# Where the low parts of weight slabs are made, and when: a change to the start and to the mixing stage of a one-core encoder block

**Profile.** How to read it: one execution, slowest core, us unless ns; L and a number is a source line. 1 busy time by engine, 2 the same in 40 slices (tenths; PEclk the granted TensorE clock), 3 DMA queues, 4 the chain that set the end, 5 groups by cost and what they waited for, 6 DMA issues and landing times.

```text
span 2569.5 us, 32990 instructions
## 1 busy us (share of the span) xinstructions
PE 2104.4 (82%) x11222; PEld 1504.7 (59%) x11222; DVE 1349.8 (53%) x2197; ACT 784.5 (31%) x1048; POOL 1409.7 (55%) x882
## 2 busy tenths in 40 slices
PE   3999999999699999997288879876777777777776
PEld 2999988999699999997144334422223222222232
DVE  6456766677403222217876556756445444444444
ACT  3566656666336655442110111111101000000000
POOL 2455544555869888785555746554444433433432
PEclk9999999999899999998699999999999999999999
DMA  4889888889345666655899999999999999999997
GB/s 148 215 217 224 208 215 205 218 215 232 109 142 179 189 187 181 221 179 191 326 381 392 412 395 387 410 422 381 421 421 422 422 421 421 422 422 422 422 422 302
DMA packets 295517, 778.48 MB, mean 303 GB/s; under 512 B 18228, under 2 KB 217604, under 8 KB 228868
## 3 DMA queue, kind: packets, MB, share of 16 engines
q0 software_dynamic: 85248, 578.85, 59.7%
q1 hardware_dynamic: 210196, 198.72, 25.4%
HBM read 733.46 MB, written 2.10 MB: 286 GB/s over the span
## 4 chain that ended last, share of the span: by engine, by line
DMA 43%; PE 16%; issue 15%; POOL 12%; DVE 9%; ACT 3%; POOLq 0%; SPq 0%; DVEq 0%; ACTq 0%
DMA mem_b<-in_peer_v,route 19%; POOL wlo L407 10%; DMA gain<-in_peer_u,route 9%; DMA wlo<-raw_all 7%; PE ps L735 6%; DMA raw_all<-in_w_in 5%; PE ps L492 3%; PE ps L494 3%; PE ps L493 3%; ACT wlo L768 1%; DMA mem_a<-in_peer_u,route 1%; ACT whi L766 1%; POOL mem_b L426 1%; DVE gain L1534 1%; DMA mem_a<-in_peer_v,route 1%
## 5 line engine op out<-in xcount | busy, mean ns | idle before, releaser
L735 PE MATMUL ps<-mem_b,rinv 128*128 128x512 f32 x1920 | 908.1, 619 | 328.7 <-DMA mem_b<-in_peer_v,route 238.9
L735 PEld LDWEIGHTS ps<-mem_b,rinv 128*128 128x128 f32 x1920 | 357.2, 195 | 861.3 <-issue 463.2
L407 POOL TENSOR_TENSOR wlo<-raw_all,whi 128x1024 fp32r<-128x1024 f32 x276 | 747.9, 2716 | 198.2 <-ACT whi L766 197.4
L492 PE MATMUL ps<-h_split,whi 128*128 128x272 f32 (+1 forms) x2064 | 609.4, 295 | 40.5 <-DMA wlo<-raw_all 25.1
L494 PE MATMUL ps<-h_split,wlo 128*128 128x272 f32 (+1 forms) x2064 | 594.0, 288 | 0.0
L493 PE MATMUL ps<-h_split,whi 128*128 128x272 f32 (+1 forms) x2064 | 593.0, 287 | 0.0
L426 POOL DMA_INDIRECT mem_b<-in_peer_v,route x248 | 282.5, 1139 | 498.9 <-PE ps L735 415.2
L766 ACT ACTIVATE whi<-raw_all 128x1024 fp32r<-128x1024 f32 x356 | 373.9, 1056 | 503.1 <-PE ps L494 367.9
L492 PEld LDWEIGHTS ps<-h_split,whi 128*128 128x128 f32 x2064 | 395.0, 191 | 59.2 <-issue 31.4
L1534 DVE CUSTOM_DVE_ANT_0 gain<-gain,rows 128x2048 f32<-128x2048 f32 x120 | 280.3, 2336 | 270.0 <-DMA gain<-in_peer_u,route 261.2
L493 PEld LDWEIGHTS ps<-h_split,whi 128*128 128x128 f32 x2064 | 394.6, 191 | 5.2 <-issue 4.8
(11 more groups left out here) (252 smaller groups left out, 2025.5 us busy)
## 6 DMA issues: line engine op xcount, KB each, us to landing
raw_all<-in_w_in SPq DMA_DIRECT2D x196, 512.0 KB, 4.6
wlo<-raw_all POOLq DMA_DIRECT2D x80, 512.0 KB, 5.5
raw_all<-in_w_in SPq DMA_DIRECT2D x64, 256.0 KB, 4.9
raw_all<-in_ssd_out SPq DMA_DIRECT2D x32, 512.0 KB, 3.4
raw_all<-in_cf_out SPq DMA_DIRECT2D x32, 512.0 KB, 3.4
raw_all<-in_w_o SPq DMA_DIRECT2D x32, 512.0 KB, 3.4
raw_all<-in_peer_wq SPq DMA_DIRECT2D x32, 512.0 KB, 13.6
mem_b<-in_peer_v,route POOLq DMA_INDIRECT x248, 15.2
```

The lines of the kernel that those rows point to most:

```text
L407: pool.tensor_tensor(wlo[q][:, :, :], raw[q][:, :, :], f32(whi[q][:, :, :]), ALU.subtract).then_inc(lo_ready[q], 1)
L492: pe.matmul(o, w_hi, hi, start=(k == 0), stop=False)
L735: last = pe.matmul(v_bank(tile_v, c), diag[b], vbuf[b][:, c * 512:(c + 1) * 512], start=False, stop=False, skip_group_check=True)
```

**Old kernel.**

| what | value |
|---|---|
| time, median of 3 (lowest, highest) | 2571.05 us (2569.4, 2575.64) |
| profiled execution: time, span | 2571.28 us, 2569.5 us |
| TensorE, VectorE, GpSimd, ScalarE busy | 82%, 53%, 55%, 31% of the span |
| mean granted TensorE clock | 0.964 of full speed |
| 0 to 40 us: TensorE, VectorE, GpSimd busy | 5.79, 31.46, 12.90 us |
| 660 to 680 us: TensorE, VectorE, GpSimd busy | 2.67, 20.00, 20.00 us (GpSimd: one instruction) |
| 700 to 720 us: TensorE, VectorE, GpSimd busy | 20.00, 0.00, 16.83 us |

**Task.**

```python
h = layer_norm(concatenate([meta, x]), ln0_g, ln0_b)           # 272 rows
proj = h @ w_in                                                # z, xbc, dt, conformer value and gate, two mixing gates
y = gated_rmsnorm(ssd(conv4(xbc), softplus(dt + dt_bias), -exp(a_log)) + d * xs, z)
c = causal_dwconv(c_val * sigmoid(c_gate), cf_dw_w, cf_dw_b)   # 31 taps for each channel
c = silu(layer_norm(c, cf_ln_g, cf_ln_b))                      # mean and variance over channels
m = (sigmoid(g_ssd) * (y @ ssd_out) + sigmoid(g_cf) * (c @ cf_out)) @ w_o
h = layer_norm(alpha * h + m, ln1_g, ln1_b)
h = layer_norm(alpha * h + peer(h), ln2_g, ln2_b)              # 16 experts for each of 8 heads, gathered by index
```

**Patch.** It has four parts. (1) At the start the statistics and the normalising of the meta rows change places with those of `x`, the square-root table is loaded ahead of need, the three transposes of parameters stand ahead of slab 0 instead of behind it, and the skip weights come as one row sent to all partitions, from which VectorE copies two halves, instead of two transfers of single values. The tables of the time steps are turned behind slab S_GROUP+1 instead of ahead of it. (2) The low parts of slab 0 come from adding transfers in all four units, those of the first two mixing pairs from adding transfers in units 0 and 2. (3) The last group's taps are split, 12 before the first mixing product on VectorE and 19 after it. (4) For the channel mean and variance VectorE first sums 16 tiles into one, and TensorE multiplies one tile by `avg` instead of 16.

```diff
+ADD_PAIRS = 2
+S_ADD = S_SSD + 2 * ADD_PAIRS
-LN_X, LN_META, LN_H1, LN_OUT = (0, 2), 1, 3, 5
+LN_X, LN_META, LN_H1, LN_OUT = (0, 1), 2, 3, 5
...
-        hsm = [scr[0:HEADS, i, :] for i in range(12)]
+        hsm = [mem_a[0:HEADS, 4864 + L * i:4864 + L * (i + 1)] for i in range(12)]
...
# sync
-            d2 = A["ssd_d"][0].rearrange("(t u) -> u t", u=2)
-            with nc.allow_non_contiguous_dma(reason="32 values"):
-                for u in range(2):
-                    sp.dma_start(dcol[HD * u:HD * u + HD, :],
-                                 d2[u:u + 1, :].to_broadcast([HD, KT])).then_inc(param_loaded, 16)
+            sp.dma_start(dboth, A["ssd_d"][0].partition_broadcast(P)).then_inc(param_loaded, 16)
...
# gpsimd
-            low_parts(0)
-            with pool.Fori(S_GROUP, S_SSD) as s:
+            for q in range(UNITS):
+                add_raw(0, q)
+            with pool.Fori(S_GROUP, S_ADD) as s:
                 for q in range(UNITS):
                     if q in BY_DMA:
                         add_raw(s, q)
                     else:
                         low_parts(s, (q,))
-            with pool.Fori(S_SSD, S_WQ + 2) as s:
+            with pool.Fori(S_ADD, S_WQ + 2) as s:
                 low_parts(s)
...
# tensor
-                if t == 0:
-                    turn(TURN_META, [meta_t[:, k * P:(k + 1) * P] for k in range(KT)], [(ln_done, 4 * (LN_META + 1))])
+            turn(TURN_META, [meta_t[:, k * P:(k + 1) * P] for k in range(KT)], [(ln_done, 4 * (LN_META + 1))])
+            turn(TURN_PARAM, [prow], [(param_loaded, 16 * 13)])
+            turn(TURN_PARAM + 1, [convrow])
+            turn(TURN_PARAM + 2, [cfrow[:, a, :] for a in range(4)])
             pe.wait_ge(turned_hi, TURN_PARAM)
             pe.wait_ge(turned_lo, 4 * NT + 1)
             product(0, 0, h_all, tiles=1, stage="first")
-            turn(TURN_PARAM, [prow], [(param_loaded, 16 * 14)])
-            turn(TURN_PARAM + 1, [convrow])
-            turn(TURN_PARAM + 2, [cfrow[:, a, :] for a in range(4)])
             pe.wait_ge(x1_ready, 1)
             product(S_GROUP, 0, h_all, stage="group")
...
-            mix_pair(0, 0, S_SSD, y_act, [(ynorm_ready, GROUPS)])
-            mix_pair(1, 0, S_SSD, y_act)
-            pe.wait_ge(cf_ready, GROUPS + 1)
-            for k in range(KT):
-                last = pe.matmul(T0[:, 0:SEQ], avg[:, :], cT[:, k, :], start=(k == 0), stop=(k == KT - 1))
-            last.then_inc(mean_done, 1)
-            mix_pair(2, 0, S_SSD, y_act)
+            def channel_mean(n, bank_, done_):
+                pe.wait_ge(csum_ready, n + 1)
+                pe.matmul(bank_[:, 0:SEQ], avg[:, :], v2[:, n, :], start=True, stop=True).then_inc(done_, 1)
+
+            mix_pair(0, 0, S_SSD, y_act, [(ynorm_ready, GROUPS)], stage="group")
+            mix_pair(1, 0, S_SSD, y_act, stage="group")
+            mix_pair(2, 0, S_SSD, y_act, middle=lambda: channel_mean(0, T0, mean_done))
+            mix_pair(3, 0, S_SSD, y_act, middle=lambda: channel_mean(1, T1, cvar_done))
...
# scalar
+            sqrt_table()
             ln_sd(LN_X[0])
...
+            x_copies(0)
+            ln_sd(LN_X[1], mv=hmv[1], sd=hsd[1])
+            ln_sd(LN_META, META)
+            high_parts(0, (0, 1), negated=True)
+            x_copies(1)
+            high_parts(0, (2, 3), negated=True)
...
# vector
-            layer_norm(LN_X[0], rows[:, 0, :], gain_load=32)
+            dve.wait_ge(gain_loaded, 32)
+            normalise(LN_X[0], rows[:, 0, :])
...
-            normalise(LN_META, meta_t, META)
-            for q in range(2, 4):
+            for q in range(4):
                 turned_low(turn_x(0, q), q, META, META + P)
             normalise(LN_X[1], rows[:, 1, :], mv=hmv[1], sd=hsd[1])
+            normalise(LN_META, meta_t, META)
...
-            taps(GROUPS - 1, 0, KF)
...
-            with dve.Fori(0, 2) as i:
-                mix_first(i)
+            def channel_sum(n, tiles):
+                dve.tensor_reduce(v2[:, n, :], tiles.rearrange("p a b -> p b a"), AX.X, ALU.add).then_inc(csum_ready, 1)
+
+            taps(GROUPS - 1, 0, 12)
+            mix_first(0)
+            taps(GROUPS - 1, 12, KF)
+            mix_first(1)
+            dve.wait_ge(cf_ready, GROUPS + 1)
+            channel_sum(0, cT)
             dve.wait_ge(mean_done, 1)
```

More of the change, by code:

```diff
@@ L139, in build @@
         prow = mem_b[0:96, 0:128]
+        dboth = mem_b[:, 768:768 + HEADS]
         convrow = mem_b[:, 128:256]
@@ L192, in build @@
         lo_ready = [sem(f"lo_ready{i}") for i in range(UNITS)]
-        lo_landed = {q: sem(f"lo_landed{q}") for q in BY_DMA}
+        lo_landed = [sem(f"lo_landed{i}") for i in range(UNITS)]
         u_loaded = [sem(f"u_loaded{i}") for i in range(UB)]
@@ L215, in build @@
             "c_ready"))
-        m_ready = sem("m_ready")
+        m_ready, csum_ready = sem("m_ready"), sem("csum_ready")
         res_ready, res_turned, res_copied = sem("res_ready"), sem("res_turned"), sem("res_copied")
@@ L231, in build @@
         TURN_X = 0
-        TURN_META = TURN_X + 4
-        TURN_PARAM = TURN_X + 4 * NT + 1
+        TURN_META = TURN_X + 4 * NT
+        TURN_PARAM = TURN_META + 1
         TURN_KEYS = TURN_PARAM + 3
@@ L240, in turn_x @@
         def turn_x(t, q):
-            return TURN_X + 5 * t + q
+            return TURN_X + 4 * t + q
         def turn_h1(t, q):
@@ L246, in bank @@
         def bank(i):
-            return ps[:, 4 + i % 4, :]
+            return ps[:, 1 if i == TURN_META else 4 + i % 4, :]
         def slab_done(eng, s):
@@ L282, in low_done @@
         def low_done(eng, s, q, stage):
-            if q in BY_DMA and stage == "group":
-                eng.wait_ge(lo_landed[q], s * 16 + (16 - 16 * S_GROUP))
+            if stage == "first" or q in BY_DMA and stage == "group":
+                eng.wait_ge(lo_landed[q], s * 16 + 16)
             else:
-                eng.wait_ge(lo_ready[q], s + (1 - 5 * GROUPS * (q in BY_DMA and stage == "late")))
+                eng.wait_ge(lo_ready[q], s - (S_ADD - 1) * (q in BY_DMA))
         def settle(eng):
@@ L354, in _, with load_pair @@
                 load_group(g)
[L355 to L359, removed]
+            def load_pair(i, before, between):
+                load(i * 2 + S_SSD, w_in, i * SW + OFF_GSSD, before)
+                load(i * 2 + (S_SSD + 1), ssd_out, i * SW, between)
+            for i in range(ADD_PAIRS):
+                load_pair(i, "group", "group")
+            load_pair(ADD_PAIRS, "group", "late")
+            with sp.Fori(ADD_PAIRS + 1, NS) as i:
+                load_pair(i, "late", "late")
             with sp.Fori(0, NS) as i:
@@ L410, in add_raw @@
             def add_raw(s, q):
-                pool.wait_ge(neg_ready, s * len(BY_DMA) + (BY_DMA.index(q) + 1 - S_GROUP * len(BY_DMA)))
+                if isinstance(s, int) and s == 0:
+                    pool.wait_ge(neg_ready, q + 1)
+                else:
+                    pool.wait_ge(neg_ready, s * len(BY_DMA) + (BY_DMA.index(q) + 1 + UNITS - S_GROUP * len(BY_DMA)))
                 settle(pool)
                 pool.dma_start(f32(wlo[q][:, :, :]), raw[q][:, :, :], accum_op=ALU.add).then_inc(lo_landed[q], 16)
-            low_parts(0)
-            with pool.Fori(S_GROUP, S_SSD) as s:
+            for q in range(UNITS):
+                add_raw(0, q)
+            with pool.Fori(S_GROUP, S_ADD) as s:
                 for q in range(UNITS):
@@ L470, in turn @@
                     pe.wait_ge(s, n)
-                if i >= 4:
+                if i >= 4 and i != TURN_META:
                     pe.wait_ge(turned_hi, i - 3)
@@ L477, in turn @@
                     n = src.shape[0]
-                    last = pe.transpose(ps[0:src.shape[1], 4 + i % 4, at:at + n], src, ident[0:n, 0:n])
+                    last = pe.transpose(bank(i)[0:src.shape[1], at:at + n], src, ident[0:n, 0:n])
                     at += n
@@ L517, in _, with tables @@
             product(0, 0, h_all, tiles=1, stage="first")
-            turn(TURN_PARAM, [prow], [(param_loaded, 16 * 14)])
-            turn(TURN_PARAM + 1, [convrow])
-            turn(TURN_PARAM + 2, [cfrow[:, a, :] for a in range(4)])
             pe.wait_ge(x1_ready, 1)
             product(S_GROUP, 0, h_all, stage="group")
[L524 to L531, removed]
+            def tables():
+                pe.wait_ge(turned_hi, TURN_KEYS)
+                pe.wait_ge(tabs_ready, 1)
+                dtv, ncs, wst = hsm[4], hsm[5], hsm[6]
+                for n, (tab, c) in enumerate(((dtv, 1), (dtv, 2), (ncs, 1), (ncs, 2), (wst, 1), (wst, 0))):
+                    a, b = CHUNKS[c]
+                    pe.transpose(T1[0:b - a, n * HEADS:(n + 1) * HEADS], tab[:, a:b], ident[0:HEADS, 0:HEADS])
+                pe.matmul(T1[:, 6 * HEADS:7 * HEADS], hsm[7][:, 0:P], ident[0:HEADS, 0:HEADS],
+                          start=True, stop=True).then_inc(tabs_done, 1)
             def group(g, first=False):
@@ L540, in group @@
```

(93 more changed lines are left out.)

**After the run.** Faster: a run takes 1.1% less time than it did.

The kernel after takes 2544.61 us (median of 4 runs, 2537.73 to 2550.34) against 2573.35 us for the kernel before: ratio 0.9887, 95% interval 0.9856 to 0.9918. Its profiled execution took 2545.54 us, with a span of 2543.6 us. On a second chip, beside runs of the kernel before there, it took 2539.27 us against 2576.85 us: ratio 0.9868, interval 0.9840 to 0.9895.

What follows compares the result with a forecast made beforehand. TensorE was taken to idle for other engines, first for VectorE's layer norm. Terms 9 + 7 - 2.5 + 9 - 3 + 6.5 = 26 us, from 2571 to 2545 us, range 2526 to 2561.

Steps and rivals of the forecast that it cites:

- The forecast of 26 us: Whole kernel: gains at the start and in the mixing stage, less costs, sum to 26 us, from 2571 to 2545.
- its terms for the mixing stage: Mixing stage: 9 us less waiting, 3 us lost to adding transfers, 6.5 us saved on the channel mean.
- The layer norm at the start: Start: without GpSimd's subtractions VectorE's two meta passes shrink by about 8 us, slab 0 starts 8 to 10 earlier; 9 counted.
- Parameter transposes ahead of slab 0: Slab 0 to the next slab: transposes ahead release ScalarE's copies, so 17.5 us become about 10; 7 saved.
- 2 to 3 us given back by the later tables of the time steps: After the start: later tables may cost 2 to 3 us of the gain; 2.5 counted in the sum.
- The wait of 21.3 us in the mixing stage: Mixing stage: splitting the taps at 12 of 31 cuts TensorE's wait for one GpSimd subtraction to 12 us; 9 saved.
- the adding transfers, which had been put at 3: Mixing stage: adding transfers in four slabs may pace TensorE 3 us worse.
- units 1 and 3 must lose in both stretches: Mixing stage: subtractions of units 1 and 3 still fall into both stretches of taps, so 12 us of waiting remain.
- The channel means, 6.5 us: Channel mean: 32 matmuls, 7.1 us, shrink to two; 6.5 us saved if VectorE's sums hide behind slabs.
- The later stages are untouched, so the gain reaches the end: Stages behind the change: untouched, so the whole gain of 26 us arrives at the kernel's end.

**Why the prediction was nearly right in its sum, and where its steps missed.**

The cause of the measured outcome, outright: TensorE lost less time in two places. At the start group 0 ended 12.9 us earlier (139.9 to 127.0), and between the first and the last sigmoid of the mixing pairs 361.5 us passed instead of 379.9, 18.4 us less. (These are the first pair of profiles; a second pair, one of each kernel on another chip, has 16.6 and 23.3 us.) Of these 18.4 us, 10.8 are busy time (350.2 us instead of 361.0, at a mean granted clock of 0.98 instead of 0.97), with the matmuls for the channel mean and variance down from 14.2 us to 1.2, and 7.6 are idle time (11.3 us instead of 18.9). With the start alone and the mixing stage as before the kernel was 15.4 us faster in the median (ratio 0.9938, 0.9915 to 0.9962), and that stage was as long as before, 380.1 us. With all of it the ratio was 0.9887 (0.9856 to 0.9918) on one chip, 28.7 us, and 0.9868 (0.9840 to 0.9895) on another, 37.6 us. The forecast of 26 us met the first of these partly by luck: its terms for the mixing stage came to 12.5 us where 18.4 were found.

- **The layer norm at the start, 9 us forecast: right, 8.8 measured, and in the main for the reason given.** The reason was that GpSimd's four subtractions slow VectorE's passes beside them. With slab 0 turned over to adding transfers, each pass over the meta tile took 2.8 us instead of 7.0 and slab 0 started at 37.73 instead of 46.55. With the subtractions put back and the new order kept, the passes beside them grew from 2.8 to between 4.9 and 6.0 us, and slab 0 started at 44.57: 6.8 of the 8.8 us belong to the subtractions, 2.0 to the rest of the new start.
- **Parameter transposes ahead of slab 0, 7 us: right.** From the start of slab 0 until the next slab's first adding transfer had landed, 17.5 us became 10.2. The copy that the transfer needs began 2.4 us after slab 0 started instead of 10.0.
- **2 to 3 us given back by the later tables of the time steps: not shown.** In the first pair of profiles the gain of 16 us at the second slab is 12.9 at the end of group 0, but TensorE waited only 1.4 us for the tables. In the second pair group 0 ends 16.6 us earlier (142.0 to 125.4), and six profiles with the new start and slab 0's adding transfers have it at 122.7 to 127.3: a loss of this size lies within the scatter.
- **The wait of 21.3 us in the mixing stage, forecast to fall to 12: it fell to 5.0 for GpSimd, with 6.3 for the adding transfers, which had been put at 3.** That is 11.3 in all where 15 were forecast. The two stretches of taps lasted 10.93 and 14.91 us, as forecast (near 10 and near 15). The step that failed is that units 1 and 3 must lose in both stretches: subtractions spanned 7.2 and 14.0 us there, but TensorE waited for one of them only.
- **The reason behind that step was incomplete.** It took GpSimd to be the one held. In a second profile of the kernel before, VectorE was held instead: the same 60 taps took 49.3 us, not 23.6, and TensorE waited 22.4 us for the mixing product queued behind them. With the split, the first product stands behind 12 taps of each channel and not 31, which shortens the wait in either case. It needs no transfers beside it: with GpSimd subtracting every unit of the mixing pairs, the taps split and the sums on VectorE kept, TensorE waited 10.2 us for the two engines, 357.4 us passed from first to last sigmoid and the ratio was 0.9847 (0.9830 to 0.9864). The transfers in the mixing pairs, to which the prediction gave a share in the gain, are worth nothing measurable beside the split: on one chip 2539.27 us with them and 2538.62 without. With the taps whole and the transfers kept, TensorE waited 13.1 us for one subtraction and the stage took 364.1 us, 2.6 and 6.1 more than in the two profiles of the kernel after. The split without the sums was not run.
- **The channel means, 6.5 us: under-sized by half; by the rows 13.0.** The 7.1 us of matmuls were those of the mean alone. The variance had another 32, 7.1 us more, just behind the stretch of the trace that the prediction used. The 64 matmuls became 4, and the sums of 7.7 us each on VectorE appear in no wait of TensorE. This part was not run by itself, so its share is read from TensorE's busy time, 10.8 us less in the first pair of profiles and 9.9 in the second. With the taps in one piece the stage was still 15.8 us shorter than before, though TensorE waited 13.1 us there for a subtraction.
- **"The later stages are untouched, so the gain reaches the end": it failed in the first pair of profiles and held in the second.** In the first the experts' loop started 36.9 us earlier and ended 26.5 us earlier, as it took 1260.8 us instead of 1250.4. So more than 26 us had been gained upstream (3.7 of the 36.9 fall in the groups behind the first, which scatter by 12.5 us over nine profiles), and the sum met the time partly because this loop was long. In the second pair the loop started 42.9 us earlier and ended 43.1 us earlier, with lengths of 1252.9 before and 1252.7 after. So it is mostly scatter. Early loops averaged 1256.3 us in five profiles and late ones 1249.2 in four; a real share is not excluded, and no cause for it was found.

The Trainium skill, SBUF — State Buffer, section "Who interferes with whom", says that a VectorE instruction with two SBUF inputs contends with a GpSimd instruction that reads SBUF, and that issue order and not the shape of the operation decides who loses; by its section "SBUF: two separate sides" the other one blocks fully. The traces agree on the contention and that the shape does not decide: the same kernel had its taps at 23.6 us in one execution and at 49.3 in another. That the order decides they do not bear out for a whole stretch of taps. GpSimd's timeline for the two executions of the kernel before, the first from 640 to 740 us, the second from 655 to 690:

```profile
659.37 38.56 POOL L407 TENSOR_TENSOR wlo<-raw_all,whi 128x1024 fp32r<-128x1024 f32 x7 [7.78 <-ACT whi L766]
```

```profile
664.42 27.96 POOL L407 TENSOR_TENSOR wlo<-raw_all,whi 128x1024 fp32r<-128x1024 f32 x11 [7.88 <-ACT whi L766]
```

In both the taps began 1.38 us ahead of the first subtraction (657.99 and 663.04 us), yet GpSimd lost in the one and VectorE in the other. And the hold went further than one instruction: with the taps whole in the changed kernel, one subtraction that takes 2.4 us elsewhere spanned 22.05 us while 60 taps ran one behind the other.

**What to carry to other kernels.**

Where two engines hold each other off, look for what queues behind the loser: long runs of small instructions are best cut at the point where another engine waits for something that needs only the first part, and this shortens the wait whichever engine loses. Before a transfer replaces an operation to avoid such a hold, try the cut without it; here the transfers added nothing measurable to it. Size a term over the whole stage and not over one stretch of the trace: here a second set of equal matmuls stood just behind the stretch, and the term was worth twice as much. Read a gain at the marks between stages as well as at the end, and take the end's scatter (loops of 1252.7 and 1260.8 us in one kernel) from more than one profile.

**What was not expected of the hardware.**

The same kernel can lose its 21 to 22 us in two ways. In one execution VectorE's taps run at full speed and GpSimd's subtraction stands; in another eleven of GpSimd's subtractions take 27.96 us, 2.5 each against the usual 2.4, and the 60 taps take 49.3 us. TensorE loses about the same: 21.3 us waiting for GpSimd, or 22.4 waiting for VectorE. The hold can last through many instructions of the winner, not only through one.
